# A norm's sums of squares folded on VectorE before one ones-matmul, and the opening of a two-block transformer kernel divided into quarters

### Which function is being tuned?

```python
def _rmsnorm(h, g):
    y = h * lax.rsqrt(jnp.mean(h * h, axis=-1, keepdims=True) + NORM_EPS)
    return y * g

def _modnorm(h, g, shift, scale):            # first block: shift and scale come from c @ w_mod + b_mod
    return _rmsnorm(h, g) * (1.0 + scale) + shift

def _ffn_half(h, g, shift, scale, gate, w_in, w_out):
    a, b = jnp.split(_modnorm(h, g, shift, scale) @ w_in, 2, axis=-1)
    return h + 0.5 * gate * ((silu(a) * b) @ w_out)

# first block, each of 2 layers: m = silu(c) @ w_mod[i] + b_mod[i], in 9 parts
#   h = ffn_half(h, .. m[0:3]); h = h + m[5] * mixer(modnorm(h, .. m[3:5])); h = ffn_half(h, .. m[6:9])
#   the mixer is a 2-D Fourier transform with a product, then retention

def second_block(x, ...):
    for l in range(2):
        f = _swiglu(_rmsnorm(h, ff1_norm_pre[l]), w_gate, w_up, w_down)
        h = h + 0.5 * _rmsnorm(f, ff1_norm_post[l])
        m = _hybrid_mixer(_rmsnorm(h, mix_norm_pre[l]), ...)
        h = h + _rmsnorm(m, mix_norm_post[l])
        f = _swiglu(_rmsnorm(h, ff2_norm_pre[l]), ...)
        h = h + 0.5 * _rmsnorm(f, ff2_norm_post[l])
```

### What does the change do?

Sums of squares: VectorE adds the two halves of `acc` (`dve_fold_sums`), and one ones-matmul over `acc[:, 0]` takes the place of two; in the six stages inside a product the last squares are added and folded as well, so that one takes the place of four, also in the row-wise sums. Behind a product this one matmul stands after the last block, no more between the last two units. Opening: `x` arrives in four loads with a semaphore each; the 16 loads of `w_mod` are cut as quarters of 256 columns of both parts, in the order of `FIRST_LOADS`; quarter 0 is multiplied after the first sums, quarters 1 to 3 between the tiles of the first product's first pass, and each sets the coefficients of two feature tiles. The first two weight units are split before the norm's root, the next two after the fourth tile.

```diff
-STARTUP = [(0, 0, 0), (0, 0, 1)]
+QUARTERS = 4
+QUARTER_BANK = (5, 0, 1, 5)
+FIRST_LOADS = ([("startup", r) for r in range(0, 4)] + [("main", u) for u in (0, 1)]
+               + [("startup", r) for r in range(4, 12)] + [("main", u) for u in (2, 3)]
+               + [("startup", r) for r in range(12, 16)])
...
         if self.squares:
-            out["sq"], out["sum"], out["tail"] = 5, 2, 1
+            out["sq"], out["sum"], out["tail"] = 5, 3, 1
...
-        self.reader = [("startup", r) for r in range(startup * DT)]
-        self.place(gemms[0], range(RING), 0)
+        self.reader = list(FIRST_LOADS)
+        gemms[0].lead = [FIRST_LOADS.index(("main", u)) for u in range(RING)]
...
+            return [Stage("gain", {"uhi": DT, "ulo": DT, "sq": 4, "sum": 4}, gain=(l, pre)),
...
+        first_squares = (acc, tmp1, tmp2, ride_in_g[:, 1, 1, :].rearrange("p (a n) -> p a n", a=2))
...
 def sp_startup(sp, first_gemm):
-            for r in range(DT * len(STARTUP)):
-                sp_ride(sp, r, Group(*STARTUP[r // DT]), r % DT)
-            for u in range(RING):
-                sp_main(sp, first_gemm, {"unit": 0}, 0, u)
+            for at, (kind, i) in enumerate(FIRST_LOADS):
+                if kind == "main":
+                    sp_main(sp, first_gemm, {"unit": 0}, 0, i)
+                else:
+                    quarter, part, k0 = i // 4, i % 4 // 2, 4 * (i % 2)
+                    col = part * D + quarter * UCOLS
+                    sp_slot_free(sp, at)
+                    sp.dma_start(raw[:, at % RING, 0:4 * UCOLS].rearrange("p (k n) -> p k n", k=4),
+                                 rows(T["w_mod"][0])[:, k0:k0 + 4, col:col + UCOLS]).then_inc(raw_landed[at % RING], 16)
...
                         added_squares(eng, g.tokens, 1 if u == 0 else 2, t)
+                        if u:
+                            dve_fold_sums(eng, g.tokens, 2, t)
...
+        def pe_quarter(pe, quarter):
+
+
+
+            if quarter == 0:
+                pe.wait_ge(cond_ready, 1)
+            if quarter == 3:
+                pe.wait_ge(coef_ready, 1)
+            for r in range(4 * quarter, 4 * quarter + 4):
+                at, part, half = FIRST_LOADS.index(("startup", r)), r % 4 // 2, r % 2
+                pe.wait_ge(raw_landed[at % RING], at // RING * 16 + 16)
+                for k in range(4):
+                    blocks32 = raw[:, at % RING, k * UCOLS:(k + 1) * UCOLS].rearrange("p (j q n) -> p q j n", q=4, n=32)
+                    for q in range(4):
+                        ins = pe.matmul(ps[32 * q:32 * q + 32, QUARTER_BANK[quarter], 64 * part:64 * part + 64],
+                                        cond_cols[:, 4 * half + k, :], blocks32[:, q, :, :],
+                                        start=half == 0 and k == 0, stop=half == 1 and k == 3)
+                ins.then_inc(startup_used, 1)
+
         def pe_startup(pe, t):
-
-
-
-            pe.wait_ge(cond_ready, 1)
-            for r in range(DT * len(STARTUP)):
-                i, k = r // DT, r % DT
-                if r == DT:
-                    pe_stats(pe, stats(NTOK), t)
-                pe.wait_ge(raw_landed[r % RING], r // RING * 16 + 16)
-                for q in range(4):
-                    ins = pe.matmul(ps[32 * q:32 * q + 32, RIDE_BANK + i, 0:SEQ], cond_cols[:, k, :],
-                                    in_blocks32(raw[:, r % RING, 0:D])[:, q, :, :], start=k == 0, stop=k == DT - 1)
-                ins.then_inc(startup_used, 1)
-
-        def dve_startup(dve, order):
-            turned = tmp2[:, 0, 0:SEQ].rearrange("p (j n) -> p j n", n=32)
-            for i, which in enumerate(STARTUP):
-                dve.wait_ge(startup_used, DT * (i + 1))
-                if i > 0:
-                    dve.wait_ge(coef_ready, i)
-                dve.transpose(turned, ps[:, RIDE_BANK + i, 0:SEQ].rearrange("p (j n) -> p j n", n=32)
-                              ).then_inc(startup_turned, 1)
-                dve.wait_ge(startup_turned, i + 1)
-                dve_modulation(dve, Group(*which), turned[:, :, 0:2], order)
+            for m in (0, 2):
+                pe.wait_ge(sums_ready, m // 2 + 1)
+                for i in range(2):
+                    ins = pe.matmul(ps[:, STAT, :], ones[:, :], first_squares[m][:, i, :], start=m == 0 and i == 0,
+                                    stop=m == 2 and i == 1)
+            ins.then_inc(stat_ready, 1)
+            pe_quarter(pe, 0)
+
+        def dve_quarter(dve, quarter, order):
+
+            two = slice(2 * quarter, 2 * quarter + 2)
+            turned = ride_in_g[:, quarter % 2, 0, 0:4 * 32].rearrange("p (j n) -> p j n", n=32)
+            bias = lambda part: vecs("b_mod", 8 * part + 2 * quarter, 2).unsqueeze(2).to_broadcast([P, 2, 2])
+            gain = vecs("norm_g", 2 * quarter, 2).unsqueeze(2).to_broadcast([P, 2, 2])
+            shift, scale = mod[:, 0, two, :], mod[:, 0, 8 + 2 * quarter:10 + 2 * quarter, :]
+            dve.wait_ge(startup_used, 4 * quarter + 4)
+            dve.transpose(turned, ps[:, QUARTER_BANK[quarter], 0:4 * 32].rearrange("p (j n) -> p j n", n=32)
+                          ).then_inc(startup_turned, 1)
+            dve.wait_ge(startup_turned, quarter + 1)
+            dve.tensor_tensor(shift, turned[:, 0:2, 0:2], bias(0), ALU.add)
+            order.link(dve.tensor_tensor(scale, turned[:, 2:4, 0:2], bias(1), ALU.add))
+            dve.scalar_tensor_tensor(coef[:, 0, two, :], scale, 1.0, gain, ALU.add, ALU.mult).then_inc(coef_ready, 1)
 
...
             for k in range(kt):
+                if g.more.get("opens") and k0 + k in (1, 3, 5):
+                    pe_quarter(pe, (k0 + k + 1) // 2)
                 arrived(pe, g, t, k0 + k)
...
                         ins.then_inc(unit_used, 1)
-                        if u == g.units - 2:
-                            pe_stat_sums(pe, g.tokens, t["sum"] + 2)
...
             dve.wait_ge(squares_ready, t["sq"] + m + 1)
-            if m == 2:
-                dve.wait_ge(sums_ready, t["sum"] + 1)
+            if m >= 2:
+                dve.wait_ge(sums_ready, t["sum"] + m - 1)
             dve.tensor_tensor(acc[:, :, 0:n], acc[:, :, 0:n], tmp1[:, :, 0:n], ALU.add).then_inc(sums_ready, 1)
+
+        def dve_fold_sums(dve, n, added, t):
+
+            dve.wait_ge(sums_ready, t["sum"] + added)
+            dve.tensor_tensor(acc[:, 0, 0:n], acc[:, 0, 0:n], acc[:, 1, 0:n], ALU.add).then_inc(sums_ready, 1)
...
-        def pe_stat_sums(pe, n, sums):
-
-            pe.wait_ge(sums_ready, sums)
-            for i in range(2):
-                pe.matmul(ps[:, STAT, 0:n], ones[:, :], acc[:, i, 0:n], start=i == 0, stop=False)
-
         def pe_stats(pe, g, t):
-            n, sums, squares = g.more["tokens"], t["sum"], t["sq"]
-            if not g.more.get("begun"):
-                pe_stat_sums(pe, n, sums)
-            for i in range(2):
-                if g.more.get("begun"):
-                    pe.wait_ge(squares_ready, squares - 1 + i)
-                elif i == 0:
-                    pe.wait_ge(squares_ready, squares)
-                ins = pe.matmul(ps[:, STAT, 0:n], ones[:, :], tmp1[:, i, 0:n], start=False, stop=i == 1)
+            n, tail = g.more["tokens"], g.more.get("begun")
+            pe.wait_ge(sums_ready, t["sum"])
+            ins = pe.matmul(ps[:, STAT, 0:n], ones[:, :], acc[:, 0, 0:n], start=True, stop=not tail)
+            for b in range(2 if tail else 0):
+                pe.wait_ge(squares_ready, t["sq"] - 1 + b)
+                ins = pe.matmul(ps[:, STAT, 0:n], ones[:, :], tmp1[:, b, 0:n], start=False, stop=b == 1)
             for tb in range(n // P if g.more.get("by_row") else 0):
-                for i in range(4):
-                    ins = pe.matmul(ps[:, STAT, n + tb:n + tb + 1], (acc, tmp1)[i // 2][:, i % 2, tb * P:(tb + 1) * P],
-                                    ones[:, 0:1], start=i == 0, stop=i == 3)
+                ins = pe.matmul(ps[:, STAT, n + tb:n + tb + 1], acc[:, 0, tb * P:(tb + 1) * P], ones[:, 0:1],
+                                start=True, stop=True)
             ins.then_inc(stat_ready, 1)
...
             n = g.more["tokens"]
-            if g.more.get("mod") and k == 0:
+            if g.more.get("lead"):
+                act.wait_ge(coef_ready, k // 2 + 1)
+            elif g.more.get("mod") and k == 0:
                 act.wait_ge(coef_ready, t["group"])
...
             for k in range(DT):
                 act_apply_tile(act, g, t, k)
-                if g.more.get("lead") and k < RING:
-                    split_hi(act, g.more["lead"], t, 0, k)
+                if g.more.get("lead") and k == 3:
+                    split_hi(act, g.more["lead"], t, 0, 2)
+                    split_hi(act, g.more["lead"], t, 0, 3)
...
-            if k in (3, 5):
+            if k in (3, 5, 7):
                 dve_add_squares(dve, SEQ, k // 2, t)
+            if k == 7:
+                dve_fold_sums(dve, SEQ, 3, t)
...
             dve_scaled(dve, g, t, 0)
             for k in range(DT):
```

(60 more changed lines are left out.)

### Where does the old version spend its time?

The page is one execution under the profiler, slowest core; times in us unless marked ns, Lnnn a source line. Parts: engine busy times, 40 slices in busy tenths (PEclk is TensorE's granted clock), DMA queues, the critical chain, the costliest instruction groups (busy, mean ns, idle before and its releaser), DMA issues.

```text
span 2882.0 us, 43616 instructions
## 1 busy us (share of the span) xinstructions
PE 2760.4 (96%) x18070; PEld 2467.1 (86%) x18070; DVE 1709.2 (59%) x2035; ACT 1144.4 (40%) x1430; POOL 0.9 (0%) x13
## 2 busy tenths in 40 slices
PE   6999998999999999999998999999889999998998
PEld 3878877778887888878998999999779999986997
DVE  3774654677324753544456655666776566576764
ACT  4322224422224322234244544444444444444443
POOL 0000000000000000000000000000000000000000
PEclk8999999999999999999999999999999999999999
DMA  7654530365322653534223565575326646641463
GB/s 237 192 181 130 174 129 30 118 196 183 99 93 93 198 188 125 175 124 125 88 88 110 172 191 177 173 222 156 116 74 190 186 151 198 193 146 58 151 193 128
DMA packets 371093, 428.67 MB, mean 149 GB/s; under 512 B 13952, under 2 KB 351104, under 8 KB 370816
## 3 DMA queue, kind: packets, MB, share of 16 engines
q1 hardware_dynamic: 370224, 424.79, 47.6%
q10 hardware_dynamic: 720, 1.74, 0.2%
HBM read 425.43 MB, written 1.05 MB: 148 GB/s over the span
## 4 chain that ended last, share of the span: by engine, by line
PE 85%; DVE 8%; ACT 4%; issue 2%; DMA 1%; SPq 0%; DVEq 0%; ACTq 0%
PE ps L1034 25%; PE ps L1036 25%; PE ps L1035 25%; PE ps L1052 3%; DVE w_lo L701 1%; ACT w_hi L692 1%; DMA raw<-in_w_mod 1%; DVE rstd L1202 1%; PE ps L1208 1%; PE ps L1219 1%; DVE tmp L1318 1%; PE ps L1392 1%; PE ps L1757 1%; PE ps L794 1%; DVE cx L1895 1%
## 5 line engine op out<-in xcount | busy, mean ns | idle before, releaser
L701 DVE TENSOR_TENSOR w_lo<-raw,w_hi 128x1024 fp32r<-128x1024 f32 (+1 forms) x672 | 799.1, 1199 | 836.5 <-ACT w_hi L692 829.4
L1034 PE MATMUL ps<-u_hi,w_hi 128*128 128x256 f32 (+1 forms) x3520 | 1121.6, 319 | 47.8 <-DVE u_lo L1271 9.5
L1036 PE MATMUL ps<-u_hi,w_lo 128*128 128x256 f32 (+1 forms) x3520 | 1111.6, 316 | 0.0
L1035 PE MATMUL ps<-u_lo,w_hi 128*128 128x256 f32 (+1 forms) x3520 | 1111.5, 316 | 0.0
L692 ACT ACTIVATE w_hi<-raw 128x1024 fp32r<-128x1024 f32 (+1 forms) x672 | 690.1, 1035 | 1010.6 <-PE ps L1036 929.4
L1034 PEld LDWEIGHTS ps<-u_hi,w_hi 128*128 128x128 f32 x3520 | 663.2, 188 | 111.5 <-issue 34.5
L1036 PEld LDWEIGHTS ps<-u_hi,w_lo 128*128 128x128 f32 x3520 | 664.5, 189 | 46.8
L1035 PEld LDWEIGHTS ps<-u_lo,w_hi 128*128 128x128 f32 x3520 | 663.4, 188 | 46.5 <-issue 0.2
L1034 PE MATMUL ps<-g_hi,w_hi 128*128 128x256 f32 (+1 forms) x1408 | 452.1, 321 | 0.0
L1036 PE MATMUL ps<-g_hi,w_lo 128*128 128x256 f32 (+1 forms) x1408 | 449.3, 319 | 0.0
L1035 PE MATMUL ps<-g_lo,w_hi 128*128 128x256 f32 (+1 forms) x1408 | 449.2, 319 | 0.0
(11 more groups left out here) (241 smaller groups left out, 2045.2 us busy)
## 6 DMA issues: line engine op xcount, KB each, us to landing
raw<-in_ffn_w_in SPq DMA_DIRECT2D x176, 512.0 KB, 4.3
raw<-in_w_mod SPq DMA_DIRECT2D x144, 512.0 KB, 4.4
raw<-in_ff_w_gate SPq DMA_DIRECT2D x88, 512.0 KB, 4.0
raw<-in_ff_w_up SPq DMA_DIRECT2D x88, 512.0 KB, 4.3
raw<-in_ffn_w_out SPq DMA_DIRECT2D x64, 512.0 KB, 3.4
raw<-in_ff_w_down SPq DMA_DIRECT2D x64, 512.0 KB, 3.8
raw<-in_ret_w_in SPq DMA_DIRECT2D x48, 512.0 KB, 3.6
raw<-in_w_in SPq DMA_DIRECT2D x36, 512.0 KB, 4.0
```

Of the source, the lines that this page charges most:

```text
L701: dve.tensor_tensor(w_lo[:, slot, at], raw[:, raw_slot, 0:cols], w_hi[:, slot, at].bitcast(f32), ALU.subtract).then_inc(lo_ready, 1)
L1034: pe.matmul(out, w_hi[:, slot, cols], hi, start=first, stop=False, **check)
L1035: pe.matmul(out, w_hi[:, slot, cols], lo, start=False, stop=False, **check)
L1036: return pe.matmul(out, w_lo[:, slot, cols], hi, start=False, stop=last, **check)
```

### How long did it take before?

| what | value |
|---|---|
| time, median of 3 runs | 2901.82 us (2880.17 to 2901.9) |
| profiled execution: its time, its span | 2883.81 us, 2882.0 us |
| mean granted TensorE clock | 0.989 |
| TensorE busy | 2760.4 us, 96% of the span |
| VectorE busy, ScalarE busy | 1709.2 us (59%), 1144.4 us (40%) |
| chain of waits, by engine | PE 85%, DVE 8%, ACT 4%, issue 2%, DMA 1% |
| DMA | 428.67 MB, mean 149 GB/s |

### Faster or slower?

Faster: a run takes 1.0% less time than it did.

The changed kernel takes 2865.1 us (median of 4 runs, 2859.51 to 2870.67) beside 2900.32 us (4 runs) of the kernel before; the ratio is 0.9895, 95% interval 0.9854 to 0.9935. The kernel before was run again beside the experiments; its median over 22 runs is 2894.74 us (2881.03 to 2903.51).

The account below looks back on a forecast made before the run. The prediction took TensorE to bound the kernel nearly everywhere. 23 us saved on the sums, less 5 us for a later end of the first pass, made 18 us net; it forecast 2870 us, range 2848 to 2892.

Parts of the forecast that it names:

- The sums: Tails and stages inside a product: fewer ones-matmuls save about 16 us (line 1208), 5 (line 1219) and 2 (row-wise), 23 us.
- VectorE's added work: In the tails and stages: the added VectorE folds run beside TensorE's product and should cost nothing.
- the one matmul left in a tail: After a tail's last product, where TensorE idles for ScalarE's square, 15.3 us over 18 waits: it should cost nothing.
- The opening: Start of the kernel: the first pass was expected to end 5 us later, between 12 earlier and 15 later.
- a quarter's matmuls: Between tiles of the first pass: narrow matmuls for 128 records take up to 7.7 us, by guess 4.
- The first tile: In the first product, which started at 48.22 us before: with quarters its first tile comes near 33 us.
- the chain of some 3 us behind a quarter: In the first pass: each multiplied quarter then passes VectorE, ScalarE and VectorE, about 3 us.
- The net forecast: Whole kernel: 18 us off, about 2865 beside the profiled 2884; 2870 us forecast as other runs lie near 2902.

Follow-up runs that it names:

- the tails unfolded: The changed kernel, but with two ones-matmuls over the unfolded halves of the sums behind the product in the 12 tails: 2884.93 us.
- the two loads aside: The changed kernel, but with weight units 2 and 3 of the first product in their own buffer, issued behind units 0 and 1: 2864.19 us.

### Why was the prediction right in its range, and where it missed?

The change makes the kernel faster by 1.05% (2865.1 us against 2900.3, ratio 0.9895, interval 0.9854 to 0.9935), and the main cause is the ones-matmuls that left TensorE's order: with the folded sums alone, and the opening as before, the kernel took 2867.2 us against 2894.7 of the kernel before (ratio 0.9921), while the opening in quarters alone took 2890.85 (ratio 0.999, not to be told from 1). The forecast was 2870 us, in a range of 2848 to 2892, with 0.58 for a change within 1% and 0.36 for one faster than that; the measured 1.05% lies just beyond 1%, and its interval reaches to both sides of it.

- The sums were forecast at 23 us: 16 from the matmuls over the summed halves, 5 from those over the last squares, 2 from the row-wise ones. The kernel with that part alone is 23 us faster by its ratio and 27.5 by its medians; in the traces it is 21.8 us at one pace of the products, and some 26 with the stretches at the low clock and an opening that was 1.5 us earlier taken out too, an estimate. The reasoning held as well: TensorE was busy for 96% of the span, the matmuls stood on the chain of waits, and VectorE's added work (1709.2 us busy before, 1720.4 with the sums alone) did not show in the end.
- That the one matmul left in a tail would cost nothing, as TensorE waits there for ScalarE's square anyway, held: 15.3 us of such waiting became 4.8, and a 512-wide tail is 2.75 us from product to sums before and after. The fold is needed for it: with two matmuls in the same place it is 3.43 us, and the kernel some 5.6 us longer at one pace and clock and with an equal opening.
- The opening was forecast to end its first pass 5 us later than before, and this step failed. In the changed kernel's trace the pass ended 1.0 us earlier (71.6 us against 72.6), and in two other kernels with the same opening at 72.8 and 73.8, while the old opening ended its pass at 71.1 in another trace: the effect can't be told from the spread, which is near 2 us. What was mis-sized is the price of a quarter's matmuls, guessed at 4 us and feared at 7.7: the 128 narrow matmuls of a quarter take 1.99 us, which over the three quarters inside the pass is 6 us. That is the size of the miss, but the forecast's 5 us was not added up from its terms, and others moved too. The first tile came at 31.31 us and not near 33. Of the chain of some 3 us behind a quarter only 0.80 showed, as TensorE had the next tile's products (2.9 us) to do meanwhile. That the earlier start would be eaten up inside the pass was right: 16.9 us were won and 15.9 given back, 5.8 to the quarters' matmuls between the tiles, 6.9 to waits, 2.3 to products at half the clock behind a wait of 5.25 us. That wait was the one for loads that the ring of four slots held back: with two weight loads taken out of the ring the pass ended another 5.2 us earlier.
- The net forecast was 18 us less than before. In the two profiled executions it is 24.5 us at one pace and some 27 with the low clock out: an opening that cost nothing instead of 5, and sums nearer 26 than 23. That 2870 came within 5 us of 2865.1 is in part luck: it starts from 2888, between the profiled 2884 and the other runs near 2902, which is 12 us below the 2900.3 measured for the kernel before, and the gain is 17 us larger than the 18 forecast; the two errors nearly cancel. The prediction knew neither of the two paces nor of the clock's later falls, and only split that difference. The gains of the medians, 35 us in the first comparison and 30 against the 22 later runs of before, have an interval of 19 to 42 us in the first of the two, so they do not contradict the 27. Whether the change itself shifts the share of the 118 ns pace stays open: with the tails unfolded the medians differ by 19.8 us from the changed kernel's, far more than the 5.6 that the matmuls cost.

### What carries over to other kernels?

Where TensorE is the bound, as here, a small matmul of a reduction costs its full time inside a product, and nothing where the engine waits for the next operand anyway; fold on an engine with room until what is left fits that wait, and place it there. An opening that starts the product earlier wins only what the last part of the pass wins: follow the chain of loads, slots and conversions to the last tile before pricing the first one, and look for the idle time after which the clock falls again. When one execution differs from the next by 20 us, compare the spacing of like instructions and the granted clock behind each pause in the traces before comparing times.

### What did the runs show of the hardware that was not expected?

- Two paces of the same products. 256-column matmuls with a weight load each follow one another at 113 ns or at 118 ns, at the full granted clock, with no idle time, and a loop of some 150 us keeps its pace; of the 512-column products 94 to 95% follow at 226 or 227 ns in each trace. In six traces the 118 ns pace cost between 17.6 and 32.3 us. What sets it was not settled: in the stretches looked at it changed only at a pause of TensorE, and the same loop had either pace in different kernels. The Trainium skill, in TensorE: Matmul & The Clock Gate, section "Back-to-back issue gap", gives N/2.4 + 2.5 ns for one matmul by itself at the full clock, by which I estimate 109 ns at 256 columns. The same section of the Trainium skill sets streams with a weight load for each matmul apart from that formula. The traces here are such streams and have 113 and 118.
- Narrow matmuls on 32 columns of weights cost no more in sum than wide ones. A load of 512 KB took about 0.5 us as 32 records of 64 columns (128 in 1.99 us) and as 8 of 256 columns (32 in 1.93 us).
- The clock behind a pause. In the opening of the changed kernel, after 15.31 us without work the first 512-column products ran at 0.43 us and later ones at 0.23; after 5.25 us without work they were at 0.43 again, and after 1.53 us, with the two loads aside, they stayed at 0.23. Later the same pause of 2.67 us was followed by the full clock in three traces (83 products in the next 10 us in that of the changed kernel) and by stretches at the low one in three (61 with the tails unfolded). The mean granted clock from 40 to 60 us, 0.83 in the changed kernel and 1.00 with the loads aside, in the same columns as the stretches above:

```profile
40.00:60.00 20.00, 13.95 (x170) 10.64 (x168) 7.74 (x13) 9.41 (x17) 0.00 (x0) 0.83 0.74 239
```

```profile
40.00:60.00 20.00, 17.67 (x313) 13.65 (x311) 9.24 (x19) 12.06 (x23) 0.00 (x0) 1.00 0.71 235
```

The two levels are 1.2 and 2.4 GHz; the second stretch at the lower one was 2.1 us (5.0 less 2.9) of the 5.2 that the loads aside gave back.
